# Prompt attention: one of the copies of the transposed weights goes from ScalarE to VectorE

## What was changed

In steps with two pieces of keys (blocks 4 to 7 of each pair, 16 of the 32 steps), piece 0 of the second head of the transposed weights, 128 x 512, is copied out of its PSUM bank by VectorE and not by ScalarE. VectorE copies the piece of step s in step s + 2, after its two scans and ahead of its two products; for the last two steps it copies after the loop. The copies have a semaphore of their own, and TensorE waits for it where it writes the bank again and where it multiplies by the values.

```diff
+        by_dve = lambda item: item[0] == "turn" and item[2] == 1 and item[3] == 0 and item[1] % BLOCKS >= 4
+        taken_act = lambda n: sum(x[0] == "turn" and not by_dve(x) for x in items[:n])
+        taken_dve = lambda n: sum(by_dve(x) for x in items[:n])
...
                             for item in of_chunk(i - 2, c):
-                                take(item)
+                                if not by_dve(item):
+                                    take(item)
...
+                def take_other_head(s):
+                    item = ("turn", s, 1, 0)
+                    if s >= 0 and by_dve(item):
+                        v.wait_ge(S["turned"], number[item] + 1)
+                        v.wait_ge(S["pv"], s - 1)
+                        v.tensor_copy(wT[:, s % 2, 1, 0:HALF], ps[4 + number[item] % 2]).then_inc(S["dve_taken"], 1)
...
                         v.tensor_tensor_scan(back, back, back, 1.0, ALU.mult, ALU.min).then_inc(S["scanned"], 1)
+                    take_other_head(s - 2)
                     for h in range(2):
                         v.wait_ge(S["chance"], 2 * m - 1 + h)
...
+                for s in range(STEPS - 2, STEPS):
+                    take_other_head(s)
...
                             pe.wait_ge(S["v_rows" if before[2] else "k_rows"], before[1] * 2 + before[3] + 1)
+                        elif by_dve(before):
+                            pe.wait_ge(S["dve_taken"], taken_dve(n - 1))
                         else:
-                            pe.wait_ge(S["taken"], sum(x[0] == "turn" for x in items[:n - 1]))
+                            pe.wait_ge(S["taken"], taken_act(n - 1))
...
-                    pe.wait_ge(S["taken"], sum(x[0] == "turn" for x in items[:number[of_step(s)[-1]] + 1]))
+                    pe.wait_ge(S["taken"], taken_act(number[of_step(s)[-1]] + 1))
+                    if by_dve(("turn", s, 1, 0)):
+                        pe.wait_ge(S["dve_taken"], taken_dve(number["turn", s, 1, 0] + 1))
```

More of the change, by code:

```diff
@@ L2493, in attention @@
         names = ("bias_in", "signed", "consts", "edges", "z_ps", "kept", "chance", "scanned", "weighted", "turned", "taken",
-                 "k_rows", "v_rows", "pv", "out_sb")
+                 "k_rows", "v_rows", "pv", "out_sb", "dve_taken")
         S = {n: self.sem(f"at_{n}") for n in names}
```

## What the kernel has to compute

```python
def sb_weights(z, q_pos, k_pos):
    mask = k_pos[None, :] < q_pos[:, None]
    log_keep = jnp.where(mask, jax.nn.log_sigmoid(-z), 0.0)
    after = lax.cumsum(log_keep, axis=z.ndim - 1, reverse=True) - log_keep
    return jnp.where(mask, jnp.exp(jax.nn.log_sigmoid(z) + after), 0.0)

def sb_prompt(q, k, v, bias):                      # q, k, v (1, 1024, 8, 64)
...
    def block(args):
        q_blk, q_p = args                          # 128 queries
        z = jnp.einsum('bqhd,bkhd->bhqk', q_blk, k).astype(F32) * scale + bias_f
        w = sb_weights(z, q_p, k_pos)
        return jnp.einsum('bhqk,bkhd->bqhd', w.astype(v.dtype), v)
```

## Baseline

| what | value |
|---|---|
| median of 3 executions | 2846.04 us (2841.91 to 2854.45) |
| profiled execution, own time | 2848.97 us |
| its span in the profile | 2847.3 us |
| PE (TensorE matmul) busy in the span | 2616.9 us, 92% |
| DVE (VectorE) busy | 2042.4 us, 72% |
| ACT (ScalarE) busy | 848.9 us, 30% |
| 32 steps of the prompt attention | about 1293 to 1449 us of the span |

### Profiler output for the unedited kernel

How to read it: one execution, slowest core, us unless ns; L and a number is a source line. 1 busy time by engine, 2 the same in 40 slices (tenths; PEclk the granted TensorE clock), 3 DMA queues, 4 the chain that set the end, 5 groups by cost and what they waited for, 6 DMA issues and landing times. The chain is left out here.

```text
span 2847.3 us, 46030 instructions
## 1 busy us (share of the span) xinstructions
PE 2616.9 (92%) x15819; PEld 2117.8 (74%) x15819; DVE 2042.4 (72%) x2814; ACT 848.9 (30%) x1538; POOL 374.4 (13%) x588
## 2 busy tenths in 40 slices
PE   6779899999999999998859889998989999999998
PEld 4457666666666667875534689884979999999998
DVE  6549999988998956777773273538367677777767
ACT  4231112111122124018941451413233222222225
POOL 1010032322223220220042000033000000000000
PEclk8789999999999999999989989999989999999999
DMA  9876699989899863544167641126101112111121
GB/s 354 299 259 201 177 326 327 333 301 324 298 332 341 314 203 130 151 123 96 32 192 252 237 134 52 45 82 229 53 23 46 59 44 59 44 44 44 44 59 75
DMA packets 346757, 479.78 MB, mean 169 GB/s; under 512 B 35400, under 2 KB 228293, under 8 KB 344750
## 3 DMA queue, kind: packets, MB, share of 16 engines
q1 hardware_dynamic: 303718, 334.87, 35.9%
q0 software_dynamic: 42448, 142.33, 14.4%
q10 hardware_dynamic: 408, 0.31, 0.0%
HBM read 452.96 MB, written 22.36 MB: 167 GB/s over the span
## 5 line engine op out<-in xcount | busy, mean ns | idle before, releaser
L111 PE MATMUL banks<-ffn_ghi,whi 128*128 128x344 f32 (+1 forms) x880 | 318.0, 361 | 18.8 <-DVE xT L2249 10.4
L84 ACT ACTIVATE whi<-raw 128x1024 fp32r<-128x1024 f32 (+1 forms) x118 | 121.4, 1041 | 675.1 <-PE banks L113 582.8
L113 PE MATMUL banks<-ffn_ghi,wlo 128*128 128x344 f32 (+1 forms) x880 | 310.1, 352 | 0.0
L112 PE MATMUL banks<-ffn_glo,whi 128*128 128x344 f32 (+1 forms) x880 | 308.8, 351 | 0.0
L111 PE MATMUL banks<-a_hhi,whi 128*128 128x512 f32 x704 | 287.9, 409 | 6.9 <-DVE wlo L88 6.1
L611 POOL DMA_DIRECT2D ffn_vt<-in_cache_v_dram x384 | 206.1, 537 | 656.0 <-issue 651.0
L624 DVE TENSOR_TENSOR ffn_kt<-ffn_kt,ffn_q 128x1024 f32<-128x1024 f32 x224 | 272.4, 1216 | 24.2 <-DMA ffn_kt<-in_cache_k_dram 24.0
L113 PE MATMUL banks<-a_hhi,wlo 128*128 128x512 f32 x704 | 278.4, 395 | 0.0
L112 PE MATMUL banks<-a_hlo,whi 128*128 128x512 f32 x704 | 278.2, 395 | 0.0
L629 DVE TENSOR_REDUCE ffn_z<-ffn_kt 128x16 f32<-128x1024 f32 x224 | 272.5, 1217 | 5.7
L111 PEld LDWEIGHTS banks<-ffn_ghi,whi 128*128 128x128 f32 x880 | 166.4, 189 | 67.4 <-issue 23.5
(11 more groups left out here) (506 smaller groups left out, 5938.0 us busy)
## 6 DMA issues: line engine op xcount, KB each, us to landing
ffn_kt<-in_cache_k_dram SPq DMA_DIRECT2D x448, 256.0 KB, 4.4
ffn_vt<-in_cache_v_dram POOLq DMA_DIRECT2D x384, 256.0 KB, 5.0
raw<-in_w_ffn_gate_dram SPq DMA_DIRECT2D x44, 512.0 KB, 5.1
raw<-in_w_ffn_up_dram SPq DMA_DIRECT2D x44, 512.0 KB, 5.1
raw<-in_w_ffn_down_dram SPq DMA_DIRECT2D x44, 512.0 KB, 4.6
last_kt<-in_cache_k_dram POOLq DMA_DIRECT2D x64, 256.0 KB, 3.1
s_vt<-in_cache_v_dram POOLq DMA_DIRECT2D x64, 256.0 KB, 5.5
s_vt<-in_cache_v_dram SPq DMA_DIRECT2D x64, 256.0 KB, 7.3
```

The costliest lines, as they stand in the source:

```text
L84: act.activation(self.k.whi[c % W_RING][:, 0:self.width], self.slots[s][:, 0:self.width], ACT.Copy).then_inc(self.hi_done, 1)
L111: pe.matmul(out, whi, rhi, start=first, stop=False)
L112: pe.matmul(out, whi, rlo, start=False, stop=False)
L113: return pe.matmul(out, wlo, rhi, start=False, stop=last)
```

## Expected

In attention, a phase all engines wait for, ScalarE was busiest (144 of 160 us), but order was to cost more than load: 3.0 + 3.0 = 6 us for each of three pairs and about 3 for the last, 21 us; 2866 us (2855 to 2876).

## Timing with the edit

The kernel now needs 1.5% more time.

| | before | changed |
|---|---|---|
| median of 4 executions | 2846.78 us (2841.91 to 2854.45) | 2889.2 us (2884.77 to 2893.63) |
| ratio | 1 | 1.0147, 95% interval 1.0115 to 1.0178 |
| span of the profiled execution | 2847.3 us | 2883.1 us |
| attention: first scan to the start of the last product with the values | 156.3 us | 202.7 us |

The changed kernel is 1.5% slower, 42 us; 2866 us was forecast, with at most 2876. All of it lies in the attention, which got 46.4 us longer in the profiled execution. There the phase began at 1281.81 us against 1292.98 before. The change doesn't touch what runs ahead of it: in the eight profiled executions of this document the phase begins anywhere from 1281.8 to 1303.1 us, and the program outside it takes 2675 to 2698 us. So lengths inside the phase are compared here and not the spans.

A forecast was written before the change was run, and what follows sets the result against it.

The forecast's parts named there:

- The mechanism: Blocks 6 and 7: VectorE copies only after both scans, the bank is held until then, TensorE stops, then ScalarE.
- block 7's scans 3.0 us late: Block 6: ScalarE begins the next block at 1318.7 instead of 1315.12; less the spared 0.6 us copy, 3.0 us late.
- the next pair's first `keep` another 4.7 us: Block 7: turning the next pair's rows moves from 1321.87 to 1326.6, and the first `keep` by as much, 4.7 us.
- The copy itself, priced at 0.67 us: One moved copy on VectorE, priced by the nearest row, a 512-column product, at 0.67 us.
- the work behind the stop: Block 7, after VectorE's copy at 1325.0: rest of the transposes and product with the values, about 1.6 us.
- the 1.7 us per pair that ScalarE was to get back in blocks 0 and 1: Blocks 0 and 1, short scans: the change spares ScalarE a copy each, and it gets back about 1.7 us.
- the last pair: Last pair of heads, with no pair behind it: about 3 us longer, against 6 us for each of three pairs.
- The strongest other way: Attention: slack absorbs the bank's wait, only ScalarE's load counts; 9.6 us less, 2836 us; faster by over 0.5% had 0.05.

## Looking back

### Why the prediction was right in its direction and wrong in its size

The forecast was 2866 us (2855 to 2876), and the kernel took 2889.2 us, 42 us more than before instead of about 20 (its terms add up to 21, so to 2867).

**The main cause.** VectorE copies the piece only when both scans of its step are over, so one of two PSUM banks is held for 4 to 5 us. TensorE, in its order, can't go on to the next block's work, and ScalarE, in its own, waits for TensorE. And TensorE, stopped for 4 to 5 us, comes back at half its clock: 0.50 was granted in the 5.9 us behind the first stop of the second pair. That pair of heads grew from 39.16 to 50.83 us. With VectorE's copy moved ahead of the scans it took 39.70 us, with the same copies on the same engine. So the position, with the fall of the clock that it brings, makes 11.1 of the 11.7 us, and 0.5 us is left for the load on VectorE, net of what ScalarE is spared.

**The mechanism: right.** The prediction said that holding the bank until after the scans stops TensorE and then ScalarE. It put block 7's scans 3.0 us late and the next pair's first `keep` another 4.7 us. With TensorE's stops filled by transposes whose result nobody reads, so that its clock stays at 1.00, the step from block 6's scans to block 7's takes 9.18 us against 6.28, 2.9 us more. The first `keep` of the second pair then starts 9.74 us behind the start of block 7's scans, against 5.05 before: 4.7 us more, as forecast. The copy itself, priced at 0.67 us, takes 0.673. So what was right is not luck.

**What failed first: the work behind the stop was priced at the durations that it had before.** The sum took 1.6 us for the rest of the transposes and the product with the values. They took 3.0 us (1369.50 to 1372.45 us in the trace), at a clock of one half. With the stops filled, the step from block 6 to 7 falls from 11.87 to 9.18 us and that from block 7 to the next pair from 12.06 to 10.13: 4.6 us per pair are the clock's, and over the phase 18.4 of the 46.4 us that it grew (202.7 against 184.3 us). The forecast had no term for it: this is most of what it was short of. The Trainium skill ("TensorE: Matmul & The Clock Gate", "What's actually happening") says that TensorE's low clock is the default and that "activity releases the throttle". The trace agrees: 1.00 throughout the attention of the kernel before, 0.50 behind the stops.

**What failed second: the 1.7 us per pair that ScalarE was to get back in blocks 0 and 1.** The forecast doesn't work them out; two copies of 0.60 us are 1.2. With the clock held, block 2's scans of the next pair come 4.5 us later behind block 7's than before, where the forecast had 4.7 less 1.7. So 0.2 us came back. In block 0 of the second pair ScalarE, spared one copy, waits for TensorE's next transposes instead, where before it had no wait:

```profile
1325.89 0.87 ACT L2605 ACTIVATE at_wT<-banks 128x384 f32<-128x384 f32 x2 [0.64 <-PE banks L2699]
```

In block 1 it waited 1.03 us for TensorE already in the kernel before, and a spared copy buys nothing in such a wait. With VectorE taking only the copies that it does in blocks 0 and 1, the loss is plain: the pair took 39.95 us and not less than 39.16. There VectorE comes late out of block 7's products, its copy holds TensorE for 0.75 us and ScalarE waits 0.80 us, more than the 0.60 us it is spared.

**What failed third: the last pair** was put at about 3 us, since no pair comes behind it. At full clock it grew by 7.9 us, of which 3.7 lie behind VectorE's last product (11.3 against 7.6 us to the last product with the values): the last two pieces are copied there one after the other, with TensorE in between.

**The whole sum.** At full clock the phase grew by 28.0 us against 21 forecast. The four steps from block 6 to 7 make 11.6 us (12 forecast), the three ways from block 7 to the next pair's block 2 make 13.6 (9 forecast), and the end of the last pair 3.7, with 0.6 for the copy that stands ahead of its last products (nothing forecast). Against them stand 0.4 us per pair between blocks 5 and 6, the only place besides those 0.2 us where a copy spared to ScalarE gave something back. The clock added 18.4 us.

**Position and clock are two causes.** A pair takes, in us, with 39.16 before the change:

| VectorE's copy | clock falls | clock held by added transposes |
|---|---|---|
| behind both scans | 50.8 | 46.2 |
| between them | 46.3 | 42.1 |
| ahead of them | did not fall in this pair, 39.7 | |

**The strongest other way**, that slack absorbs the wait for the bank and only the 16 copies spared to ScalarE count, 9.6 us less, did not come in any run. ScalarE's busy time per pair did fall, from 35.9 to 34.3 us (four copies of 0.60 us are 2.4), but in blocks 6 and 7 it was never alone on the path: VectorE stood still for only 0.35 us between the blocks' work. Even with VectorE's copy ahead of the scans, the kernel took 2849.15 us, ratio 1.0017 (0.9994 to 1.0040).

Open stays why the kernel with the copy ahead of the scans and the last two pieces left to ScalarE was 0.33% (0.10 to 0.55) slower, about 9 us, while its attention was 2.7 us longer in the trace. Open also is what a stop must be for the clock to fall; the last section has the rows.

### What to carry to other kernels

When work moves to another engine, ask first what is held until that engine comes to it, and who stands behind: here a copy of 0.67 us, placed behind two scans that take about 4 us together, held a bank that three engines wait on in turn. Place such a release ahead of the long instructions, not behind them. And if the change makes TensorE stop for microseconds in a phase whose granted clock is 1.00, work out the sum a second time with the work behind the stop at half the clock: here 20 matmuls took 2.40 us and not 1.31. Ask the same of the end of the phase, where an engine's last instructions stand ahead of what was moved to it.

### What the runs showed of the hardware

- Stops much shorter than those of the changed kernel brought the clock down as well. With the copy between the scans TensorE stopped 2.2 and 2.6 us, and the next product of 20 matmuls took 2.40 us against 1.31. In the kernel before the longest waits of a matmul were 1.2 us, at a clock of 1.00 throughout.
- The length of a stop alone doesn't tell. With the copy ahead of the scans TensorE stopped 1.27 us in block 7 of each of the first three pairs, and the clock stayed at 1.00. In the last pair it stopped 1.62 us there, and the 20 matmuls behind it took 2.28 us. Behind a stop of 1.73 us that followed added transposes, in another run, the clock stayed at 1.00.
- Transposes that nobody needs, put into a stop, made a pair shorter: 58 more of them, 46.20 us against 50.83. They need not fill all of it; stops of 1.2 to 1.7 us were left.
- The fallen clock cost about as much with short stops as with long ones: 3.8 to 4.2 us in a middle pair with stops of 2.2 to 2.7 us, 4.6 to 4.8 with stops of 4.1 to 4.6 us.
